# A hybrid layer on 8 cores: FFN down units between up groups, stationary output weights, attention buffers apart

**Profiler page.** The page is one execution under the profiler, slowest core; times in us unless marked ns, Lnnn a source line. Parts: engine busy times, 40 slices in busy tenths (PEclk is TensorE's granted clock), DMA queues, the critical chain, the costliest instruction groups (busy, mean ns, idle before and its releaser), DMA issues.

```text
span 351.1 us, 8495 instructions; the slowest of 8 cores (345.7 to 351.1 us)
## 1 busy us (share of the span) xinstructions
PE 299.3 (85%) x3746; PEld 208.2 (59%) x3746; DVE 149.9 (43%) x359; ACT 111.8 (32%) x247; POOL 59.5 (17%) x121
## 2 busy tenths in 40 slices
PE   6899988398999999999999699998576576566993
PEld 2345533296788885757997454654576576565441
DVE  3985759651653116531318854432042223323200
ACT  3322673245421301223345673332221121112201
POOL 9400599611110000000704400000000000000000
PEclk9899999779999999999999999999988988989898
DMA  6999160600000006000707089639999999994001
GB/s 211 300 282 328 69 240 0 240 2 0 2 2 2 2 26 215 2 2 2 241 4 242 0 238 321 194 89 357 315 334 336 311 345 342 338 343 170 0 0 30
DMA packets 6336, 56.82 MB, mean 162 GB/s; under 512 B 859, under 2 KB 859, under 8 KB 2845
## 3 DMA queue, kind: packets, MB, share of 16 engines
q1 hardware_dynamic: 6301, 56.30, 49.0%
HBM read 56.03 MB, written 0.26 MB: 160 GB/s over the span
## 4 chain that ended last, share of the span: by engine, by line
PE 70%; DVE 12%; issue 9%; ACT 5%; POOL 1%; DMA 1%; SPq 0%; DVEq 0%; ACTq 0%; POOLq 0%
PE ps L634 66%; PE ps L739 3%; DVE hT L1369 1%; DMA hT<-frame 1%; DVE q L1448 1%; ACT L1048 1%; DVE arena L1573 1%; DVE zred L1577 1%; DVE arena L1593 1%; ACT arena L1080 1%; DVE gkv L1331 1%; PE ps L705 1%; DVE arena L1596 1%; DVE gq L1331 1%; DVE rows L1459 1%
## 5 line engine op out<-in xcount | busy, mean ns | idle before, releaser
L634 PE MATMUL ps<-hT,ring 128*64 128x66 f32 (+2 forms) x432 | 71.7, 346 | 4.0 <-DVE hT L1369 3.1
L634 PEld LDWEIGHTS ps<-hT,ring 128*64 128x64 f32 (+1 forms) x432 | 35.2, 154 | 34.3 <-issue 31.6
L634 PEld LDWEIGHTS ps<-arena 128*64 128x64 f32 (+1 forms) x828 | 33.0, 142 | 13.5 <-issue 8.2
L634 PE MATMUL ps<-arena 128*64 128x64 f32 (+1 forms) x828 | 38.2, 230 | 2.9 <-DVE gkv L1538 2.9
L634 PE MATMUL ps<-mok,arena 128*64 128x66 f32 x640 | 25.4, 250 | 10.0 <-issue 10.0
L634 PE MATMUL ps<-ring,hT 128*128 128x256 f32 x128 | 31.1, 395 | 0.0
L634 PEld LDWEIGHTS ps<-mok,arena 128*64 128x64 f32 x640 | 24.4, 164 | 10.7 <-issue 10.6
L1055 ACT ACTIVATE arena<-ps 64x512 f32<-64x512 f32 x24 | 14.2, 591 | 45.3 <-PE ps L739 45.0
L634 PEld LDWEIGHTS ps<-ring,hT 128*128 128x128 f32 x128 | 24.3, 197 | 3.6
L1301 ACT ACTIVATE magz<-const,vec 128x64 f32<-128x64 f32 x44 | 11.8, 339 | 43.1 <-DVE const L1646 43.1
L1652 DVE SCALAR_TENSOR_TENSOR magz<-const,vec,magz 128x64 f32<-128x64 f32 x88 | 18.2, 278 | 13.4 <-ACT magz L1301 13.4
(11 more groups left out here) (299 smaller groups left out, 441.3 us busy)
## 6 DMA issues: line engine op xcount, KB each, us to landing
ring<-weights SPq DMA_DIRECT2D x11, 2048.0 KB, 21.4
arena<-weights SPq DMA_DIRECT2D x8, 2048.0 KB, 22.8
hT<-weights SPq DMA_DIRECT2D x2, 2048.0 KB, 24.3
hT<-frame SPq DMA_DIRECT2D x8, 256.0 KB, 6.1
ring<-weights SPq DMA_DIRECT2D x4, 512.0 KB, 10.7
rot<-weights SPq DMA_DIRECT2D x2, 1024.0 KB, 16.7
s5w<-weights SPq DMA_DIRECT2D x2, 1024.0 KB, 19.6
const<-constants SPq DMA_DIRECT2D x1, 1610.0 KB, 14.9
```

The costliest lines, as they stand in the source:

```text
L634: return pe.matmul(out, lhsT, rhs, start=start, stop=stop)
```

**Starting point.**

| | us |
|---|---|
| median of 3 runs (lowest to highest) | 359.48 (358.53 to 360.86) |
| span of the profiled execution, slowest core (core 2) | 351.1 |
| spans of the 8 cores | 345.7 to 351.1 |
| median of the runs less that span | 8.4 |

**Reference program.**

```python
x = x + jnp.concatenate([o_a, o_b, o_c, o_d], axis=-1) @ w_out
h = rmsnorm(x, norm2_g)
gate, val = jnp.split(causal_dwconv(h @ ffn_w_up, ffn_conv_w), 2, axis=-1)   # 1024 -> 2 x 2816
x = x + (jax.nn.silu(gate) * val) @ ffn_w_down                               # 2816 -> 1024
return rmsnorm(x, final_norm_g)
```

**Modification.**

- The order of the FFN units is written out (`FFN_SEQ`): three up groups, then a down unit after every two up groups, and the last two down units at the end. The loads follow this order (`STREAM`), and PE runs it. A slot that is reused waits for the unit that had it last in this order.
- The frame is the first FFN slot. The attention buffers get memory of their own (`att`, `prob0`) or regions of the constants that are no longer read, so the frame is free when the last projection that reads it (`FROM_FRAME`) is in PSUM.
- The `out` steps take the weights as the stationary operand, in strips of 64 columns, and `mix` (66 columns) as the moving one. The product comes out with the model width on the partitions, so the eight transposes fall away. The window of x is no longer loaded as 66 rows but transposed (`x2T`), from the frame's array in pieces of 66 numbers, and ahead of the first `w_out` unit in SP's order.
- DVE does both halves of the hand-over with two operations each; ACT squares `x2T`, PE sums the squares with ones (16 matmuls, between up 0 and up 1), ACT makes the factor for all partitions.
- The residual is added by 8 products of `x2T` with the identity, 16 matmuls behind up 1.

The order of the mixing steps (`ORDER`) stays.

```diff
+        att = sb("att", [P, H * L + D])
+        prob0 = sb("prob0", [WIN, L])
+        x2T = sb("x2T", [P, KD, WIN])
...
-        k96 = late[0:MLA_QK, 0:H * L].rearrange("p (h t) -> p h t", h=H)
-        mlav = late[:, H * L:H * L + D].rearrange("p (b n) -> p b n", b=BLK)
-        prob = [late[0:WIN, H * L + D + L * b:H * L + D + L * b + L] for b in range(PROBS)]
+        k96 = att[0:MLA_QK, 0:H * L].rearrange("p (h t) -> p h t", h=H)
+        mlav = att[:, H * L:H * L + D].rearrange("p (b n) -> p b n", b=BLK)
+        prob = [prob0[:], const[0:WIN, CO["mask"]:CO["mask"] + L], const[0:WIN, CO["scanmask"]:CO["scanmask"] + L]]
...
-        FFN_SLOTS = [S_S5, S_S5BUF, U_LATE % RING, S_GDN, S_GDN + 1, S_GDN + 2, S_FRAME, U_OUT0 % RING,
+        FFN_SLOTS = [S_FRAME, S_S5, S_S5BUF, U_LATE % RING, S_GDN, S_GDN + 1, S_GDN + 2, U_OUT0 % RING,
                      (U_OUT0 + 1) % RING]
...
+        FFN_SEQ = [("up", 0), ("up", 1), ("up", 2), ("down", 0), ("up", 3), ("up", 4), ("down", 1), ("up", 5), ("up", 6),
+                   ("down", 2), ("up", 7), ("up", 8), ("down", 3), ("up", 9), ("up", 10), ("down", 4), ("down", 5)]
+        STREAM = list(range(U_UP0)) + [(U_UP0 if what == "up" else U_DOWN0) + n for what, n in FFN_SEQ]
...
-            first = {S_FRAME: [(pv_done, 2 * H)], S_S5: [(y_ps, 1)], S_S5BUF: [(y_ps, 1)]}
+            first = {S_FRAME: [(tile_done, max(TN[n] for n in FROM_FRAME if n in TN) + 1)], S_S5: [(y_ps, 1)],
+                     S_S5BUF: [(y_ps, 1)]}
...
-                if u == U_UP0:
-
-                    sp.wait_ge(krot, 1)
-                    sp.dma_start(x2[:], a["window"]).then_inc(s_win, 16)
+                if u == U_OUT0:
+                    sp.dma_start(x2T[:], a["frame"].rearrange("k p t -> p k t")[:, :, W0:]).then_inc(s_win, 16)
...
-                    for hf in range(2):
-                        at = D * (arg % 4) + L * hf
-                        ins = mm(bank(2 + hf)[0:WIN], mix[:, k], slot(U_OUT0 + arg // 4)[:, at:at + L], arg == OUTS[0],
-                                 arg == OUTS[-1])
+                    for m in range(KD):
+                        at = D * (arg % 4) + P * m
+                        ins = strips(bank(2 + m // 4, WIN, WIN * (m % 4)), slot(U_OUT0 + arg // 4)[:, at:at + P], mix[:, k],
+                                     arg == OUTS[0] and m % 4 == 0, arg == OUTS[-1] and m % 4 == 3)
...
+            pe.wait_ge(h2_dve, 2)
+            for what, n in FFN_SEQ:
+                if what == "up":
...
+                    if g == 1:
+
+                        pe.wait_ge(x2_sq, 2)
+                        for k in range(KD):
+                            ins = mm(bank(6, WIN), ones[:], sqT[:, k], k == 0, k == KD - 1)
+                        ins.then_inc(row_ps, 1)
...
+                    if g == 1:
+
+                        for k in (0, 4, 1, 5, 2, 6, 3, 7):
+                            mm(bank(0, P, P * (k % 4))[OWN * (k // 4):OWN * (k // 4) + OWN], x2T[:, k, HALO:WIN], ident,
+                               k % 4 == 0, False)
+                else:
+                    u = U_DOWN0 + n
+                    pe.wait_ge(*loaded(u))
+                    for j in range(DPU * n, min(DPU * n + DPU, JF)):
+                        if j % 2 == 0:
+                            pe.wait_ge(g_ready, j // 2 + 1)
...
+            for hf in range(2):
+                act.wait_ge(x2_ready, hf + 1)
+                act.activation(sqT[:, 4 * hf:4 * hf + 4], x2T[:, 4 * hf:4 * hf + 4], ACT.Square).then_inc(x2_sq, 1)
             act.wait_ge(row_ps, 1)
-            act.activation(rstd_row, bank(6, WIN), ACT.Copy).then_inc(row_ready, 1)
+            link(act.activation(rstd_row, bank(6, WIN), ACT.Ln, scale=1.0 / D, bias=fixed[:, 0:1]))
+            act.activation(rstd_row, rstd_row, ACT.Exp, scale=-0.5).then_inc(row_ready, 1)
...
             for hf in range(2):
+                mine = slice(4 * hf, 4 * hf + 4)
                 dve.wait_ge(out_done, KD + hf)
+                dve.tensor_tensor(x2T[:, mine], x2T[:, mine], bank(2 + hf, 4 * WIN).rearrange("p (k t) -> p k t", k=4),
                                   ALU.add).then_inc(x2_ready, 1)
+                dve.wait_ge(x2_ready, hf + 1)
+                dve.tensor_tensor(h2T[:, mine], x2T[:, mine], n2[:, mine], ALU.mult).then_inc(h2_dve, 1)
```

More of the change, by code:

```diff
@@ L467, in tile_bank @@
             return SIDE[name] if name in SIDE else TN[name] % 2
-        slot_of = [u % RING if u < U_UP0 else FFN_SLOTS[(u - U_UP0) % len(FFN_SLOTS)] for u in range(UNITS)]
-        turn = [slot_of[:u + 1].count(slot_of[u]) for u in range(UNITS)]
+        FFN_SEQ = [("up", 0), ("up", 1), ("up", 2), ("down", 0), ("up", 3), ("up", 4), ("down", 1), ("up", 5), ("up", 6),
+                   ("down", 2), ("up", 7), ("up", 8), ("down", 3), ("up", 9), ("up", 10), ("down", 4), ("down", 5)]
+        STREAM = list(range(U_UP0)) + [(U_UP0 if what == "up" else U_DOWN0) + n for what, n in FFN_SEQ]
+        slot_of = {u: u % RING if u < U_UP0 else FFN_SLOTS[(n - U_UP0) % len(FFN_SLOTS)] for n, u in enumerate(STREAM)}
+        turn = {u: sum(slot_of[v] == slot_of[u] for v in STREAM[:n + 1]) for n, u in enumerate(STREAM)}
         def loaded(u):
@@ L556, in hybrid_core @@
             UNIT_FREE[u] = [(up_done, u - U_UP0 + 1)] if u < U_DOWN0 else [(down_done, u - U_DOWN0 + 1)]
+        FROM_FRAME = ("misc", "k0", "v0", "q", "k1", "v1", "ckv", "mvA", "mvB", "uA", "uB", "mk0", "mk1", "su", "zm", "cq")
         def slot_free(u):
             if turn[u] > 1:
-                return UNIT_FREE[max(v for v in range(u) if slot_of[v] == slot_of[u])]
-            first = {S_FRAME: [(pv_done, 2 * H)], S_S5: [(y_ps, 1)], S_S5BUF: [(y_ps, 1)]}
+                return UNIT_FREE[[v for v in STREAM[:STREAM.index(u)] if slot_of[v] == slot_of[u]][-1]]
+            first = {S_FRAME: [(tile_done, max(TN[n] for n in FROM_FRAME if n in TN) + 1)], S_S5: [(y_ps, 1)],
+                     S_S5BUF: [(y_ps, 1)]}
             first.update({S_GDN + n: [(late_dve[p], MIXED) for p in range(PAIRS)] for n in range(3)})
@@ L603, in _ @@
             sp.dma_start(slot(0)[:, 3 * D:], a["weights"][0][:, 3 * D:]).then_inc(loaded(0)[0], 16)
-            for u in range(1, UNITS):
+            for u in STREAM[1:]:
                 for s, n in slot_free(u):
                     sp.wait_ge(s, n)
-                if u == U_UP0:
-                    sp.wait_ge(krot, 1)
-                    sp.dma_start(x2[:], a["window"]).then_inc(s_win, 16)
+                if u == U_OUT0:
+                    sp.dma_start(x2T[:], a["frame"].rearrange("k p t -> p k t")[:, :, W0:]).then_inc(s_win, 16)
                 pieces = slots[slot_of[u]]
@@ L985, in _ @@
                     ins.then_inc(pv_done, 1)
[L988 to L1010, removed]
@@ L1013, in halves @@
[L1013 to L1022, removed]
-                    pe.wait_ge(*loaded(u))
[L1024 to L1027, removed]
+            pe.wait_ge(h2_dve, 2)
@@ new lines, in _ @@
+            for what, n in FFN_SEQ:
+                if what == "up":
+                    g, u = n, U_UP0 + n
+                    pe.wait_ge(*loaded(u))
+                    if g == 1:
[3 more added lines that the diff above has]
+                        ins.then_inc(row_ps, 1)
+                    if g >= 2:
+                        pe.wait_ge(up_scaled, g - 1)
+                    for m in range(4):
+                        for k in range(KD):
+                            ins = strips(bank(4 + g % 2, WIN, WIN * m), weights_at(u, L * k + P * m, P), h2T[:, k],
+                                         k == 0, k == KD - 1)
+                    ins.then_inc(up_done, 1)
+                    if g == 1:
[9 more added lines that the diff above has]
+                        for hf in range(2):
+                            ins = mm(bank(0)[OWN * hf:OWN * hf + OWN], g_all[:, j],
+                                     weights_at(u, D * (j % DPU) + L * hf, L), False, j == JF - 1)
@@ L1812 @@
         frame = x[OWN * core:OWN * core + L]
-        maps.append(dict(shared, frame=_np.ascontiguousarray(frame.T.reshape(KD, P, L)),
-                         window=_np.ascontiguousarray(frame[W0:]), constants=constants(core)))
+        maps.append(dict(shared, frame=_np.ascontiguousarray(frame.T.reshape(KD, P, L)), constants=constants(core)))
     aps = {n: nc.dram_tensor(n, arr.shape, F32, kind="ExternalInput").ap() for n, arr in maps[0].items()}
```

19 lines of the change are left out of this document (7 added, 12 removed).

**Estimate beforehand.** The FFN stage was taken as bound by instruction fetches slowed by weight loads. Downs ending at 329.5 instead of 345.3 save 15.8 us: span 351.1 to 335.3, plus 8.4 gives 343.7 us, range 333 to 352.

**Outcome.** The kernel now needs 5.2% less time.

Before 359.11 us (median of 4 runs, 358.53 to 360.86), after 341.24 us (median of 4, 337.81 to 343.15): ratio 0.9477 [0.9386, 0.9568]. The forecast was 343.7 us. In the profiled execution the slowest core is core 2 again, with a span of 336.0 us where 335.3 was forecast; the eight cores lie between 327.5 and 336.0 us.

The account below looks back on a forecast made before the run.

Parts of the forecast that it names:

- The reading of the gaps: FFN stage: 27.3 us of PE idle is waiting for the next 256 instructions, 7.1 us per block while weights load.
- Rival 1: FFN gaps are waits for weights and PE keeps up otherwise: a gain of 28, 331 us; chance 0.09.
- Rival 2: FFN blocks are asked for only near the previous block's end, so nothing overlaps: 356 to 360 us; chance 0.07.
- Rival 3: FFN fetches get longer as blocks follow more densely: 1% slower from 8.8 us per block; chance 0.05.
- The downs: FFN: 112 up matmuls (3.5) plus a down unit's 16 (3.5), 7.0 us together, just fill a 7.1 us fetch.
- the lower clock: FFN blocks with a down may take 8.6 us, 1.5 late, four times: 0 to 6 us, 2 taken.
- Outputs: Output steps: 256 matmuls in 7.9 us instead of 14.8, saving 6.0 after a DVE wait; net gain 4.0 (0 to 6).
- The gap of 2 us: Between 213 and 237 us, one instruction gap expected from 224 more matmuls; bounds 0 and two gaps of 3.15.
- Hand-over: From outputs to up 0: 1.5 us instead of 2.25, gain 0.7 (0 to 1.2); up 0 starts at 239.6.
- First fetch: At the edge 24 matmuls into up 0, the next block comes at 242.5 us; bounds 240.3 and 248.
- End: Loads end near 313, tenth edge 313.9, eleventh fetch 6.0 to 319.9, up 10 ends 322.1, downs 329.5 instead of 345.3.
- The 8.4 us: Amount by which the median lies above the profiled span, added to the span of 335.3 to give 343.7 us.

Follow-up runs that it names:

- experiment 5: Kernel after with only the first 512 columns of each FFN piece loaded and read by all FFN products, same instructions: 320.04 us.
- 3: Kernel after with 64 more matmuls in each of up groups 3 to 8, no more weight bytes, results unread: 354.97 us, ratio 0.987.
- 6: Kernel after with up groups 3, 5 and 7 using one matmul of 128 stationary columns instead of two strips of 64: 343.46 us, ratio 0.9493.
- 4: Kernel after with each FFN unit loaded by four DMAs with 4 KB rows, same bytes and slots: 341.7 us, ratio 0.9473.
- Experiment 2: Kernel before with only the down units moved between the up groups; outputs, buffers and slots as before: 345.61 us, ratio 0.961.
- experiment 7: Kernel after with all 11 up groups using matmuls of 128 stationary columns instead of two strips of 64: 371.84 us.

**Why the prediction was right, and where it was off.**

**The reading of the gaps held.** They are fetches of instructions that are slow while weights are loaded: every gap ends 1.2 to 1.5 us behind an instruction packet, with light loads they vanish (experiment 5), with more instructions and the same bytes the time grows (3), and with half the instructions in some groups they shrink (6), though there PE's longer work fills them too. Rival 1 (weights) is out by 3: added matmuls were not free. Rival 2 (the gap follows the work) is out by the chain after: 3.23 behind 3.96 us of work, 0.28 behind 6.93. Rival 3 (fetches get longer by more than 1.4 us) did not come: 7.27 against 7.14. Where the delay lies was seen, ahead of the packet's start; that it is the load's bytes and not their number of packets is suggested by 4, and by what rule the packet is held back stays open.

**The downs** in blocks of their own fill a block as worked out where the clock was granted at 1.00: downs 0 and 2 took 6.93 and 6.92 us for the 7.0 of the forecast. The blocks of downs 1 and 3 ran at a lower clock. Their ends are counted in up matmuls, at 3.96 us per 128, from the next gap and from the end of up 10:

```profile
280.61:288.50 7.89, 7.89 (x127) 6.18 (x128) 2.38 (x10) 1.37 (x5) 0.00 (x0) 0.84 1.03 364
309.96:318.30 8.34, 8.34 (x129) 6.15 (x130) 2.38 (x10) 1.37 (x5) 0.00 (x0) 0.80 0.63 251
```

These two stand behind gaps of 3.23 and 3.60 us, downs 0 and 2 behind 1.13 and 2.61. The instruction packets for the blocks behind downs 1 and 3 had ended at 285.90 and 314.58, over 2 us before PE got there, so here the work set the time: 0.8 and 1.2 us more than 7.1. Together that is the 2 us that the forecast took for the lower clock, in two blocks instead of four.

**Outputs.** 8.3 us (2.04 for two steps, three times 1.10, 2.97 for the last three) for the 7.9 expected. The gap of 2 us that the forecast put between 213 and 240 was 0.23 us, so from the same instruction to the end of the outputs it took 33.3 us (204.70 to 237.98) instead of 39.0 (203.05 to 242.06): a gain of 5.7 for 4.0 forecast, 6.0 had the gap been left out. The mis-sized term is the gap: 6.2 us of work per 128 matmuls covered the fetch at a DMA share of 0.56.

**Something the forecast did not have** took 1.7 us of it back on this core: that instruction came at 204.70 instead of 203.05. From 200.7 on the clock was granted at 0.57, and 50 matmuls took 4.0 us (windows after, then before):

```profile
200.70:204.70 4.00, 3.94 (x50) 2.75 (x52) 0.90 (x5) 3.01 (x4) 1.69 (x3) 0.57 0.22 49
```

```profile
200.60:203.05 2.45, 2.45 (x50) 1.84 (x52) 0.89 (x4) 2.17 (x4) 1.63 (x3) 1.00 0.00 0
203.05:242.06 39.01, 39.01 (x397) 19.87 (x397) 15.06 (x53) 14.48 (x40) 0.00 (x0) 1.00 0.76 241
```

Before, the same work ran at 1.00 in 2.45 us. PE's wait ahead of it is alike in both kernels, 1.31 us for DVE. Why the clock fell there is left open.

**Hand-over** 1.4 us (237.98 to 239.37) for 1.5: four DVE operations of 0.44, 0.43, 0.35 and 0.44, the first of them from 237.61 on beside the last output matmuls. Up 0 started at 239.37, forecast 239.6: more gained in the outputs, and nearly as much lost ahead of them.

**First fetch.** The block behind the first edge came at 243.48, forecast 242.5 within 240.3 to 248. It then ran at 0.66 and took 8.14 us, so the next came 8.32 behind it: 1.0 and 1.2 us late by these two. The forecast had no term for a lower clock in this block.

**End.** Loads ended near 317 for 313: the three units of the earlier trace rows went out at 233.13, half a microsecond sooner instead of one, and the 12.5 units from there on took some 6.7 us each for 6.3. No gap shows behind 309.96. The edge that the forecast put at 313.9 was crossed near 318.4, but the block behind it took only the 3.9 us of its work and not the 6.0 of a loaded fetch: its packet moved behind the end of the loads. Up 10 ended at 324.56 for 322.1, the downs at 330.25 for 329.5. The last 5.75 us stayed (5.8). So 15.1 us in the spans for 15.8. The nearness is in part errors that cancel: the first fetch and its block 2.2 us worse, the eleventh fetch 2.1 better; no gap in the outputs 1.7 better, the clock ahead of them 1.7 worse.

**From span to run.** The 8.4 us by which the median lay above the span was carried over as if each run took that much beyond its span. That reading was wrong: in every run that lists its cores, the time is 1.7 to 1.9 us above the span of the slowest. The rest was the choice of the execution that was profiled. Before, it was some 6.6 us shorter than the median run (8.4 less 1.8, an estimate): its slowest core was granted a clock of 0.95, those of the runs of the kernel before beside the experiments, the one of 378.26 aside, 0.89 to 0.94. After, it took 337.81 us in all, the fastest of its four, which spread over 5.3 us. So the term came out at 5.2 us (341.24 less 336.0) for 8.4, which by itself makes the forecast of the median 3.2 us too long, and the medians differ by 17.9 where the spans differ by 15.1. Experiment 2 shows the same: its downs ended at 338.20 in the trace, later than the 335 expected, and yet that run took 345.76 us for the 348.5 expected.

What stays open: how the 4.4 to 6.2 us of the other parts split between outputs, hand-over and frame slot in the time (the first two were only read from the trace, the third came out at 1.8 with overlapping intervals), by what rule an instruction packet is held back while weights load, and why the granted clock falls in some executions and on some cores.

**What to carry to other kernels.**

Idle time put down to "issue" at every 128 matmuls, in a stage where DMA is full, was a fetch of instructions in this kernel; compare the times of the instruction packets with the resumes before calling a stage bound by weights. A block's work and its gap then had a fixed sum, some 7 us, as long as the work was shorter, so work with few instructions and long durations (wide moving operands, such as the down units here) came nearly free in these blocks, where it had cost its full time behind the loads: the order alone gave 13.9 us. What had been pushed out of the blocks ran behind the loads at its own speed. Removing the gaps by longer matmuls gained nothing here (343.46 and 371.84 us for 341.24): PE's work grew, and the granted clock fell on some cores. Before adding the difference of a run's time and a profiled span as a fixed term, see whether the profiled execution was a typical one.

**What the runs showed of the hardware that was not expected.**

From the entry into one block of 256 instructions to the arrival of the next, PE took 7.1 to 7.3 us on the mean while DMA moved some 320 to 340 GB/s, and 7.5 with pieces of a quarter of the size; at a DMA share of 0.18 it took under 4 us (core 2 of experiment 5). Of that the 16 KB packet itself took 0.9 to 1.6 us in the kernel after; the wait ahead of it was 4.4 to 5.4 us under load, and within 1 us with light loads. A stage without a gap did not keep its clock: 0.82 on core 1 and 1.00 on core 2 of one execution of experiment 5 with the same work, 0.54 over 51.5 us on core 2 of experiment 7 beside 1.00 on core 0.
